# Adding the softplus of later key blocks ahead of the ones-matrix product in stick-breaking attention

### What does this kernel compute?

```python
z = jnp.einsum('bhqd,bhkd->bhqk', qb, kp) * scale
mask = s_idx < t_idx
log_keep = jnp.where(mask, jax.nn.log_sigmoid(-z), 0.0)
later = lax.cumsum(log_keep, axis=3, reverse=True) - log_keep
a = jnp.where(mask, jnp.exp(jax.nn.log_sigmoid(z) + later), 0.0)
outs.append(jnp.einsum('bhqk,bhkd->bhqd', a, vp))
```

### What does the change do?

DVE adds, after softplus, three blocks of 128 columns per head: for query block 2 the softplus of key blocks 1 and 2, for query block 3 that of 2 and 3, and for query block 3 that of 1, 2 and 3. They stand behind the 1280 columns, so that the tiles z_sp, sp_hi and sp_lo have 1664 columns, and both splits work on all of them. sb_sums multiplies each block by the triangle as before, and by the minus ones once for each target: four matmuls of 128, 256, 256 and 128 columns in place of six of 384, 256, 128, 256, 128 and 128. All triangle matmuls now come first and those of the ones behind them. ScalarE's split waits for the adds.

```diff
+SUM_0A, SUM_1, SUM_0B, SP_COLS = Z_COLS, Z_COLS + P, Z_COLS + 2 * P, Z_COLS + 3 * P
-        z_sp = sb("z_sp", [P, 2, Z_COLS])
-        sp_hi = sb("sp_hi", [P, 2, Z_COLS], F32R)
-        sp_lo = sb("sp_lo", [P, 2, Z_COLS], F32R)
+        z_sp = sb("z_sp", [P, 2, SP_COLS])
+        sp_hi = sb("sp_hi", [P, 2, SP_COLS], F32R)
+        sp_lo = sb("sp_lo", [P, 2, SP_COLS], F32R)
...
             def sb_sp_hi(hd):
-                act.wait_ge(sig("sp_done"), hd + 1)
+                act.wait_ge(sig("su_done"), 2 * (hd + 1))
...
+            def sb_later(hd):
+                sp = z_sp[:, hd % 2]
+                dve.wait_ge(sig("sp_done"), hd + 1)
+                nc.vector.tensor_tensor(sp[:, SUM_0A:SUM_0B].rearrange("p (a f) -> p a f", a=2),
+                                        sp[:, S_AT[2]:S_AT[2] + 2 * P].rearrange("p (a f) -> p a f", a=2),
+                                        sp[:, S_AT[1] + P:S_AT[1] + 5 * P].rearrange("p (a f) -> p a f", a=2)[:, :, 0:P],
+                                        ALU.add).then_inc(sig("su_done"), 1)
+                dve.wait_ge(sig("su_done"), 2 * hd + 1)
+                nc.vector.tensor_tensor(sp[:, SUM_0B:SP_COLS], sp[:, S_AT[1] + 2 * P:S_AT[1] + 3 * P], sp[:, SUM_1:SUM_0B],
+                                        ALU.add).then_inc(sig("su_done"), 1)
...
                 sb_softplus(a)
+                sb_later(a)
                 if p + 1 < DC:
                     scaled(n, sb_q[:], SB_DIM ** -0.5)
                 sb_softplus(b)
+                sb_later(b)
                 sb_sp_lo(a)
                 sb_sp_lo(b)
...
                     for kb in range(TB):
-                        for jb in range(kb, TB):
-                            c = S_AT[kb] + (jb - kb) * P
-                            part = slice(S_AT[jb], S_AT[jb] + seen_by(jb))
-                            last = nc.tensor.matmul(z[:, c:c + seen_by(jb)], neg_tri_r if jb == kb else neg_one_r[:],
-                                                    sp[:, i, part], start=False, stop=(jb == TB - 1 and sp is sp_lo),
-                                                    skip_group_check=True)
+                        c = S_AT[kb]
+                        nc.tensor.matmul(z[:, c:c + seen_by(kb)], neg_tri_r, part[:, c:c + seen_by(kb)], start=False,
+                                         stop=(kb == TB - 1 and sp is sp_lo), skip_group_check=True)
+                    two_0 = part[:, S_AT[2] + P:SP_COLS].rearrange("p (a f) -> p a f", a=2)[:, :, P:2 * P]
+                    two_1 = part[:, S_AT[3]:SP_COLS].rearrange("p (a f) -> p a f", a=2)[:, :, P:2 * P]
+                    for c, cols, rows in ((S_AT[0] + P, P, part[:, S_AT[1]:S_AT[1] + P]), (S_AT[0] + 2 * P, 2 * P, two_0),
+                                          (S_AT[1] + P, 2 * P, two_1), (S_AT[2] + P, P, part[:, S_AT[3]:S_AT[3] + P])):
+                        last = nc.tensor.matmul(z[:, c:c + cols], neg_one_r[:], rows, start=False, stop=(sp is sp_lo),
+                                                skip_group_check=True)
```

More of the change, by code:

```diff
@@ L1012, in sb_softplus @@
                 dve.wait_ge(sig("ln_done"), hd + 1)
-                nc.vector.scalar_tensor_tensor(out=z_sp[:, i], in0=z_of(i)[:, 0:Z_COLS], scalar=0.0, in1=z_ex[:, i],
+                nc.vector.scalar_tensor_tensor(out=z_sp[:, i, 0:Z_COLS], in0=z_of(i)[:, 0:Z_COLS], scalar=0.0, in1=z_ex[:, i],
                                                op0=ALU.max, op1=ALU.add).then_inc(sig("sp_done"), 1)
+            def sb_later(hd):
[8 more added lines that the diff above has]
+                                        ALU.add).then_inc(sig("su_done"), 1)
             def sb_sp_lo(hd):
@@ L1761, in sb_sums @@
                     pe.wait_ge(sig(done), hd + 1)
+                    part = sp[:, i]
                     for kb in range(TB):
-                        for jb in range(kb, TB):
-                            c = S_AT[kb] + (jb - kb) * P
-                            part = slice(S_AT[jb], S_AT[jb] + seen_by(jb))
-                            last = nc.tensor.matmul(z[:, c:c + seen_by(jb)], neg_tri_r if jb == kb else neg_one_r[:],
-                                                    sp[:, i, part], start=False, stop=(jb == TB - 1 and sp is sp_lo),
-                                                    skip_group_check=True)
+                        c = S_AT[kb]
[7 more added lines that the diff above has]
+                                                skip_group_check=True)
                 last.then_inc(sig("cum_done"), 1)
```

### What did one profiled run look like?

How to read it: one execution, slowest core, us unless ns; L and a number is a source line. 1 busy time by engine, 2 the same in 40 slices (tenths; PEclk the granted TensorE clock), 3 DMA queues, 4 the chain that set the end, 5 groups by cost and what they waited for, 6 DMA issues and landing times.

```text
span 2593.7 us, 31934 instructions
## 1 busy us (share of the span) xinstructions
PE 2544.2 (98%) x11624; PEld 2078.6 (80%) x11624; DVE 1323.2 (51%) x1666; ACT 941.5 (36%) x1230; POOL 99.9 (4%) x86
## 2 busy tenths in 40 slices
PE   7999999999999999999999999999999998999998
PEld 5888788888777788888888888888778876888887
DVE  6445543444555655544345445446779435544343
ACT  5566442233223333432234322224453452322222
POOL 1000100001000000100003000002000000000000
PEclk9999999999999999999999999999999999999999
DMA  2211232333222222333332233323212212223333
GB/s 100 64 57 49 88 94 95 97 96 121 90 74 73 73 89 81 103 97 97 96 95 94 96 97 97 97 96 107 66 57 65 66 57 81 91 96 97 97 97 105
DMA packets 62776, 226.38 MB, mean 87 GB/s; under 512 B 6768, under 2 KB 6768, under 8 KB 62576
## 3 DMA queue, kind: packets, MB, share of 16 engines
q1 hardware_dynamic: 62704, 225.39, 27.4%
HBM read 223.26 MB, written 2.10 MB: 87 GB/s over the span
## 4 chain that ended last, share of the span: by engine, by line
PE 96%; DVE 2%; ACT 1%; DMA 0%; issue 0%; SPq 0%; ACTq 0%; DVEq 0%
PE ps L1666 55%; PE ps L1669 27%; PE ps L2138 2%; PE ps L1766 2%; PE ps L1879 1%; PE ps L1711 1%; PE ps L1780 1%; PE ps L2082 1%; PE ps L1868 1%; PE ps L2108 1%; PE ps L1748 1%; PE ps L1980 1%; PE ps L1704 1%; PE ps L1698 0%; PE ps L1701 0%; PE ps L1793 0%
## 5 line engine op out<-in xcount | busy, mean ns | idle before, releaser
L454 ACT ACTIVATE w_hi<-raw 128x1024 fp32r<-128x1024 f32 x417 | 442.5, 1061 | 1324.1 <-PE ps L1669 1282.1
L1666 PE MATMUL ps<-x_hi,w_hi 128*128 128x512 f32 x2064 | 820.2, 397 | 0.0
L1666 PE MATMUL ps<-x_lo,w_hi 128*128 128x512 f32 x2064 | 806.2, 391 | 0.0
L950 DVE TENSOR_TENSOR w_lo<-raw,w_hi 128x1024 fp32r<-128x1024 f32 x417 | 512.9, 1230 | 154.1 <-ACT w_hi L454 153.7
L1669 PE MATMUL ps<-x_hi,w_lo 128*128 128x512 f32 x2064 | 509.8, 389 | 0.0
L1666 PEld LDWEIGHTS ps<-x_hi,w_hi 128*128 128x128 f32 x2064 | 388.9, 188 | 84.6 <-issue 4.3
L1666 PEld LDWEIGHTS ps<-x_lo,w_hi 128*128 128x128 f32 x2064 | 388.9, 188 | 84.6 <-issue 4.3
L1669 PEld LDWEIGHTS ps<-x_hi,w_lo 128*128 128x128 f32 x2064 | 387.4, 188 | 80.5
L1666 PE MATMUL ps<-u_hi,w_hi 128*128 128x512 f32 x864 | 336.1, 389 | 0.0
L1666 PE MATMUL ps<-u_lo,w_hi 128*128 128x512 f32 x864 | 336.1, 389 | 0.0
L1060 DVE SCALAR_TENSOR_TENSOR h<-ps,h 128x512 f32 (+1 forms) x136 | 94.1, 692 | 344.5 <-PE ps L1669 343.3
(11 more groups left out here) (307 smaller groups left out, 2223.3 us busy)
## 6 DMA issues: line engine op xcount, KB each, us to landing
raw<-in_stream SPq DMA_DIRECT2D x417, 512.0 KB, 3.5
x_tok<-in_x SPq DMA_DIRECT2D x1, 2048.0 KB, 7.5
out_x<-x_tok SPq DMA_DIRECT2D x1, 2048.0 KB, 6.6
tab_ret<-in_tables_ret SPq DMA_DIRECT2D x1, 1536.0 KB, 6.5
tab_mix<-in_tables_mix SPq DMA_DIRECT2D x1, 384.0 KB, 3.8
prm<-in_params SPq DMA_DIRECT2D x1, 302.5 KB, 7.9
tab<-in_tables SPq DMA_DIRECT2D x1, 256.0 KB, 7.7
```

Source lines behind the costliest of these rows:

```text
L454: nc.scalar.activation(w_hi[:, slot(n)], raw[:, slot(n)], ACT.Copy).then_inc(hi_done, 1)
L950: nc.vector.tensor_tensor(w_lo[:, slot(n)], raw[:, slot(n)], w_hi[:, slot(n)].bitcast(F32), ALU.subtract).then_inc(lo_done, 1)
L1666: nc.tensor.matmul(ps[:, gemm_bank(n)], w_hi[:, s, k], x(k), start=(k == 0 and i == 0), stop=False)
```

### How long did it take before?

| | |
|---|---|
| median of 3 runs | 2595.38 us |
| the profiled execution | 2595.49 us, span 2593.7 us |
| TensorE matmul busy | 2544.2 us, 98% of the span, 11624 instructions |
| DVE busy | 1323.2 us, 51% |
| ScalarE busy | 941.5 us, 36% |
| granted TensorE clock, mean | 0.993 of full speed |

### Faster or slower?

Change in run time: -0.25%.

| | before | after |
|---|---|---|
| median of 17 runs | 2596.86 us | 2591.01 us |
| ratio, 95% interval | | 0.9975, 0.9967 to 0.9982 |
| profiled execution, span | 2595.49, 2593.7 us | 2591.45, 2589.6 us |
| granted TensorE clock, mean | 0.993 | 0.991 |

The account below looks back on a forecast made before the run. TensorE was taken to bound the kernel; seven pairs give 0.92 us each, 6.4 us, the last pair nothing, so 2595.4 - 6.4 = 2589.0 us, 8 in 10 between 2585.5 and 2592.5.

Parts of the forecast that it names:

- TensorE bounds the stage: Whole kernel: TensorE bounds it, as the chain that ended last is 96% TensorE.
- What a pass loses: Stick-breaking cumulative matmuls: 0.23 us a pass for 512 columns fewer, nothing for two matmuls less, 0.92 us a pair.
- counter-case: Stick-breaking pairs: exposed weight loads, some 60 ns each, take back 0.2 us a pass; sp_lo 0.6 us later, every pair waits; 2598 us.
- The middle pairs hide the adds: Middle pairs: sp_lo of a ends near 89.7, wanted at 90.1, some 0.4 us to spare; seven pairs gain 6.4 us.
- the 0.7 us a head that was reckoned: DVE, stick-breaking part: the two added adds take about 0.7 us a head.
- the 1.14 ns that the forecast names: DVE's time a column, from which the forecast priced the two adds of a head.
- The last pair: Last pair of heads: sp_lo ends near 257.8, wanted at 256.95; the 0.9 us wait eats that pair's gain.

### Why was the prediction right, and where it was not?

The forecast was 2589.0 us, 6.4 us under before, in a range of 2585.5 to 2592.5 us; the time is 2591.01 us, 5.85 us under before, and a second set of executions gave 5.4 us. Direction and size hold, but one term of the sum was too small and one was missing. The stage gained 8.6 us, 2.2 more than forecast, and 2.7 us of that were lost outside it. That these two nearly cancel is luck.

**TensorE bounds the stage: right.** The main cause of the gain is that the cumulative matmuls of the stick-breaking part take less of TensorE's time. With the new matmuls alone, without adds and wider splits, this stage was 9.51 us shorter; with all of the change it is 8.58 us shorter (213.72 to 205.14 us).

**What a pass loses: mis-sized, and for a wrong reason.** A pass is the cumulative matmuls over the rounded part (hi) or the rest (lo) of one head's softplus; there are four in a pair of heads. The step that failed is "0.23 us a pass for the 512 columns that go, nothing further for two matmuls less". A pass lost 0.29 us (1.33 to 1.04 in the first, 1.40 to 1.10 us in the next), and a pair 1.19 us instead of 0.92. Putting the triangle's matmuls first without any other change left it at 1.33 us, so it isn't the order. With the columns of the change cut into six matmuls instead of four, the ones matrix's part took 0.67 us, against 0.76 with six matmuls and 1280 columns and 0.47 with four and 768. So 0.20 of the 0.29 us is the two matmuls less, and about 0.09 the columns. A matmul of 128 columns here costs 0.11 us from start to start (0.67 us for six), though all six use the same matrix (the trace has a weight load for each of them), and one of 256 about as much (128, 256, 256 and 128 took 0.47 us, 0.12 each); a dense one of 512 costs 0.23 us. The price of a matmul in these passes is the time of its columns or a floor of 0.11 us, whichever is more, and the old pass had five matmuls of 256 or 128 columns, at that floor, among its six of the ones matrix. Taking columns from those gives next to nothing. As an estimate from these figures (0.23 us for 512 columns, three quarters of that for 384, 0.12 for 256, 0.11 for 128), a pass adds up to 1.37 us before and 1.09 after, near the measured 1.33 to 1.40 and 1.04 to 1.10. Single starts can lie closer than the floor, 0.06 us in the kernel before (90.19 to 90.25 us, behind one of 128 columns), but the sum over a pass is as said. The forecast's own counter-case was that each short matmul pays for its weight load; if that is the floor, the old short matmuls paid it as well, so that fewer of them is a gain. The Trainium skill, page "TensorE: Matmul & The Clock Gate", section "LDWEIGHTS (loading the stationary operand)", gives the weight load as the number of weight columns divided by 1.2 in nanoseconds, an estimate of 107 ns for the 128 columns of these matrices. The measured 0.11 us a matmul agrees with that. No run here has weights of another width in these matmuls, so that the weight load makes the floor is inferred and not shown.

**The middle pairs hide the adds: right.** The forecast had sp_lo of head a ready 0.4 us ahead of its reader, measured 0.6 us. With the new matmuls the first seven pairs took 187.83 us with the adds and wide splits and 187.83 us without them, so the counter-case's wait in every pair did not come. The two adds took 0.42 and 0.29 us, the 0.7 us a head that was reckoned, though 384 columns at the 1.14 ns that the forecast names give only 0.44 us.

**The last pair: the wait was right, what it eats was not.** The forecast was a wait of 0.9 us for sp_lo that eats the whole gain of that pair. TensorE waited 0.84 us (1.88 us from the start of the hi pass to that of the lo pass, less the 1.04 us of a pass), and adds and wide splits together cost 0.93 us against the matmuls alone. But four shorter passes are worth 4 x 0.29 = 1.2 us and not 0.9, so that 0.2 us are left: from the mask matmuls of that pair (the last of its scores) to its value product it was 17.54 us before and 17.31 us after.

**What was not foreseen: later stages gave back part of it.** Stage gain 8.6 us, time gain 5.85 us. In stages that the change doesn't touch, TensorE is idle for some microseconds (2.9 of 10 in one place) and is then granted 1.2 GHz for a while. At an equal mean granted clock the changed kernel is 7.4 to 9.4 us faster (2586.7 against 2595.3 us at 0.993), but 17 of its 24 executions had 0.991, where 22 of 34 of before had 0.993 and only 5 had 0.991. With 37 dense matmuls added behind the stage, so that all later work started some 8 us later again, one of 10 executions had 0.991 and the time was 2596.1 us: 8.4 us of matmuls, of which 0.6 fill a wait, cost 5.1 us, not 7.8. This suggests that the earlier start of the later stages has to do with the lower clock, but it isn't shown. The kernel with the ones matrix's columns in six matmuls, whose later stages started within 1 us of the old place, had 0.991 in its one execution, and with the adds and wide splits alone, which made the stage only 0.6 us longer, 9 of 10 executions had 0.992 where most of before beside them had 0.993. Why one execution is granted more than the next remains open, and so does any rule for which start gets which clock. The Trainium skill, page "TensorE: Matmul & The Clock Gate", section "HAM oscillation — how this bites in real kernels", tells that gaps in TensorE's work make the next burst begin at the low clock; the windows agree, 7.10 of 10 us busy and then 0.50 granted.

### What carries over to other kernels?

Before pricing a set of short matmuls by columns, read from the starts of several in a row what one of 128 columns costs: if that is above its columns' share of a dense one, count matmuls, not columns, and look for ways to merge them into wider ones. Work moved to DVE and ScalarE is free only where the next reader is far enough off, so check the last turn of a loop, where less work lies ahead. For gains of a few microseconds compare executions at the same granted clock, and read the gain of a stage from its own two ends.

### What was not expected of the hardware?

Matmuls of 128 and of 256 columns cost nearly the same here, 0.11 to 0.12 us, also where they follow one another with the same matrix. And stages of one and the same code took from 2320.8 to 2328.5 us in eight profiles, in step with a clock shortfall of 6.8 to 15.3 us around idle stretches, a spread of 7.7 us, more than the 5.85 us that the change gained.
